# The first modulation columns in quarters instead of halves, with their matmuls inside the first projection

**Trace summary.** How to read it: one execution, slowest core, us unless ns; L and a number is a source line. 1 busy time by engine, 2 the same in 40 slices (tenths; PEclk the granted TensorE clock), 3 DMA queues, 4 the chain that set the end, 5 groups by cost and what they waited for, 6 DMA issues and landing times.

```text
span 994.0 us, 13267 instructions; the slowest of 8 cores (979.6 to 994.0 us)
## 1 busy us (share of the span) xinstructions
PE 928.4 (93%) x5049; PEld 747.1 (75%) x5049; DVE 638.4 (64%) x1110; ACT 428.1 (43%) x735; POOL 77.8 (8%) x122
## 2 busy tenths in 40 slices
PE   4879999998999899999999999999999999979996
PEld 3557657887766687777888888888897888867875
DVE  4436535325777788678877777332569844579977
ACT  5235523224667553222122321222446644467765
POOL 3001110000000001111111112000002101000000
PEclk9799999999999989999999999999999999999998
DMA  8988671103011536776777776332321731599994
GB/s 261 270 248 240 210 231 54 42 13 128 22 33 34 133 112 183 219 221 200 225 210 219 223 216 173 88 95 71 109 88 42 242 120 43 163 295 308 298 306 175
DMA packets 157753, 163.09 MB, mean 164 GB/s; under 512 B 9729, under 2 KB 134858, under 8 KB 157434
## 3 DMA queue, kind: packets, MB, share of 16 engines
q1 hardware_dynamic: 146706, 117.49, 40.1%
q0 software_dynamic: 10976, 44.76, 13.9%
q10 hardware_dynamic: 8, 0.00, 0.0%
HBM read 159.59 MB, written 2.63 MB: 163 GB/s over the span
## 4 chain that ended last, share of the span: by engine, by line
PE 73%; DVE 9%; DMA 8%; SPq 4%; ACT 3%; issue 3%; DVEq 0%; ACTq 0%
PE bank L1225 35%; PE bank L1187 11%; PE bank L1750 4%; PE bank L1289 3%; DMA late_raw<-in_w_mod 2%; SPq L911 2%; PE bank L1769 2%; PE bank L1362 2%; PE bank L1581 1%; PE bank L1494 1%; DMA wide<-in_w_mod 1%; PE bank L1514 1%; DVE late_acc L2416 1%; PE bank L1157 1%; ACT w_hi L1847 1%
## 5 line engine op out<-in xcount | busy, mean ns | idle before, releaser
L2380 DVE TENSOR_TENSOR w_lo<-raw,w_hi 128x1024 fp32r<-128x1024 f32 (+2 forms) x134 | 153.1, 1159 | 71.0 <-ACT w_hi L1847 70.6
L1225 PE MATMUL bank<-hs_hi,w_hi 128*128 128x512 f32 x416 | 165.2, 397 | 1.5 <-DVE hs_lo L2596 1.5
L1847 ACT ACTIVATE w_hi<-raw 128x1024 fp32r<-128x1024 f32 (+2 forms) x136 | 131.6, 987 | 76.0 <-DMA raw<-in_ffn_w_gu 65.5
L1225 PE MATMUL bank<-hs_lo,w_hi 128*128 128x512 f32 x416 | 162.1, 390 | 0.0
L1225 PE MATMUL bank<-hs_hi,w_lo 128*128 128x512 f32 x416 | 162.0, 389 | 0.0
L1187 PE MATMUL bank<-w_hi,hs_hi 128*128 128x256 f32 x320 | 97.7, 305 | 2.2 <-ACT z_b L1917 2.1
L1225 PEld LDWEIGHTS bank<-hs_hi,w_hi 128*128 128x128 f32 x416 | 78.1, 188 | 24.3 <-issue 5.1
L1187 PE MATMUL bank<-w_lo,hs_hi 128*128 128x256 f32 x320 | 91.8, 287 | 0.0
L1187 PE MATMUL bank<-w_hi,hs_lo 128*128 128x256 f32 x320 | 91.6, 286 | 0.0
L1225 PEld LDWEIGHTS bank<-hs_hi,w_lo 128*128 128x128 f32 x416 | 78.1, 188 | 16.6
L1225 PEld LDWEIGHTS bank<-hs_lo,w_hi 128*128 128x128 f32 x416 | 78.2, 188 | 15.1
(11 more groups left out here) (378 smaller groups left out, 1625.5 us busy)
## 6 DMA issues: line engine op xcount, KB each, us to landing
late_raw<-in_w_mod POOLq DMA_DIRECT2D x56, 512.0 KB, 5.3
raw<-in_ffn_w_gu SPq DMA_DIRECT2D x88, 256.0 KB, 4.1
piece_raw<-in_ffn_w_gu SPq DMA_DIRECT2D x88, 256.0 KB, 9.2
half_raw<-in_w_mod POOLq DMA_DIRECT2D x16, 768.0 KB, 5.7
piece_raw<-in_ffn_w_down SPq DMA_DIRECT2D x22, 512.0 KB, 9.7
wide<-in_w_mod SPq DMA_DIRECT2D x16, 512.0 KB, 11.3
raw<-in_ffn_w_down SPq DMA_DIRECT2D x32, 256.0 KB, 4.5
raw<-in_even_w_in SPq DMA_DIRECT2D x24, 256.0 KB, 7.2
```

Of the source, the lines that this page charges most:

```text
L1225: last = mm(out_of(u), wk[a], operand(o, k), start=(k == 0 and n == 0), stop=(k == u.ks - 1 and n == 2))
L1847: fn(hi, r, ACT.Copy).then_inc(hi_ready, 1)
L2380: v.tensor_tensor(lo, r, hi.bitcast(F32), ALU.subtract).then_inc(lo_ready, 1)
```

**Old kernel.**

- median of 3 runs: 997.96 us (997.33 to 1001.4)
- profiled execution: 995.7 us
- its span on the slowest core (core 5): 994.0 us
- spans of the 8 cores: 979.6 to 994.0 us
- granted TensorE clock of core 5, mean: 0.980
- TensorE (PE) busy: 928.4 us, 93%
- VectorE (DVE) busy: 638.4 us, 64%
- ScalarE (ACT) busy: 428.1 us, 43%
- HBM read: 159.59 MB, 163 GB/s over the span
- `wide<-in_w_mod`, 16 transfers of 512 KB: 11.3 us from issue to landing
- `half_raw<-in_w_mod`, 16 transfers of 768 KB: 5.7 us from issue to landing

**Reference program.**

```python
def modulate(h, shift, scale):
    return h * (1.0 + scale[:, None, :]) + shift[:, None, :]

for i in range(DEPTH):                                   # DEPTH = 2, D = 1024
    mod = jax.nn.silu(c) @ w_mod[i] + b_mod[i]           # c: [1, 1024], w_mod[i]: [1024, 6144]
    sh1, sc1, g1, sh2, sc2, g2 = jnp.split(mod, 6, axis=-1)
    h = modulate(rmsnorm(x, norm1_g[i]), sh1, sc1)
    mix = even_mixer(h, ...) if i % 2 == 0 else odd_mixer(h, ...)   # begins with h @ w_in
    x = x + g1[:, None, :] * mix
    h = modulate(rmsnorm(x, norm2_g[i]), sh2, sc2)
    x = x + g2[:, None, :] * swiglu(h, ffn_w_gu[i], ffn_w_down[i])
return rmsnorm(x, final_g)
```

**Patch.** The 2048 columns come in four quarters (shift and scale columns of 256 features each; a transfer, one 128-row block, is 256 KB instead of 512 KB). All columns of a later quarter are multiplied before the second slice of the running quarter, and the row is turned after that slice's first pass. `bqk0`'s weights come by rows of the inputs, 256 KB for a slice with all four units' columns, and are split one slice at a time, so that a slice's product waits for its own weights alone. Within a slice the matmuls go pass by pass over the units, high by high first, and each pass waits for its own operand; the last slice goes unit by unit as before. In the setup, the modulation matmuls come after all the turns of `x`. DVE scales two of the eight slices of `x` later. `half_raw` gets a third buffer, which waits for `lowrank0`, and the places of its matmuls in `bv0` move by one slot. `bv0`'s second unit is loaded after the copy of `x` to HBM.

```diff
@@ -62,6 +62,8 @@
 MODT = 6 * KD
 Y_PAIRS = (2, 3, 1, 0)
 MOD_FIRST = 2 * D
+QUARTERS = 4
+MOD_QUARTER = MOD_FIRST // QUARTERS
 MOD_HALF = 3 * D // 2
 HALF_COLS = MOD_HALF // 4
...
@@ -206,6 +208,10 @@
                            for name, dt, ring in (("raw", F32, R), ("w_lo", F32R, R), ("w_hi", F32R, W)))
 
         w_hi.append(at("w_hi2", Z, [P, 2 * SLOT], F32R))
+        bqk_raw = at("bqk_raw", R, [P, KD, 4 * P])
+        bqk_lo = at("bqk_lo", R, [P, KD, 4 * P], F32R)
+        bqk_hi = at("bqk_hi", W, [P, KD, 4 * P], F32R)
...
@@ -233,7 +239,7 @@
         rstd_wide = at("rstd_wide", Z + 78 * KB, [P, T])
 
 
-        half_raw = [at(f"half_raw{b}", Z + (9 + 6 * b) * KB, [P, MOD_HALF]) for b in range(2)]
+        half_raw = [at(f"half_raw{b}", Z + kb * KB, [P, MOD_HALF]) for b, kb in enumerate((9, 15, 40))]
         half_rows = at("half_rows", Z + 21 * KB, [P, HALF_COLS])
...
@@ -526,9 +530,22 @@
 
         MEANS_AFTER, ROWS_AFTER = 1, 2
         MEANS_AFTER, ROWS_AFTER = 1, 2
 
-        HALF_DONE = KD + 1
-        FIRST_DONE = 2 * HALF_DONE
-        HALVES = 2
+        QUARTER_DONE = KD + 1
+        FIRST_DONE = QUARTERS * QUARTER_DONE
+        LOW_SPLIT = 2
+
+        def start_split(k):
+
+            return k + (2 if k else 1)
+
+        def start_weights(k):
+
+            return [tensor[:, k, :] for tensor in (bqk_raw, bqk_hi, bqk_lo)]
+
+        def start_loaded(k):
+
+            return raw_loaded[phase["bqk0"][k % 4].first], 16 * (k // 4 + 1)
+        HALVES = QUARTERS
         BEFORE_ODD, ALL_NORMED = 2 * KD, KD
...
@@ -606,7 +623,7 @@
         halves_at = {}
         half_plan = [("use", m) for m in range(KD)] + [("turn", 0)] + [("use", KD + m) for m in range(KD)] + [("turn", 1)]
         half_places = [(name, n, slot) for name, n, slots in (
-            ("bv0", 0, (1, 3, 5, 7)), ("bv0", 1, (1, 3, 5, 7)),
+            ("bv0", 0, (3, 5, 7)), ("bv0", 1, (1, 3, 5, 6, 7)),
             ("aq0", 0, (0, 1)), ("aq0", 1, (0, 1)), ("aq0", 2, (0, 1)), ("aq0", 3, (0, 1)), ("ak0", 0, (0, 1))) for slot in slots]
         for (name, n, slot), step in zip(half_places, half_plan, strict=True):
...
@@ -919,20 +934,17 @@
             def first_mod_columns(a, k):
 
                 if a:
-                    sp.wait_ge(block_loaded[k], 16)
-                src = w["w_mod"][0, k * P:(k + 1) * P, 0:MOD_FIRST].rearrange("p (s h c) -> p s h c", s=2, h=2)[:, :, a, :]
-                sp.dma_start(wide[k][:, a * D:(a + 1) * D].rearrange("p (s c) -> p s c", s=2), src).then_inc(block_loaded[k], 16)
-
-            def bqk_halves(h):
-
-                src = rows(w["even_w_in"][0])
-                for u in phase["bqk0"]:
-                    c = 1536 + u.n * P
-                    k = slice(h * KD // 2, (h + 1) * KD // 2)
-                    dst = slot_of(raw, u).rearrange("p (k c) -> p k c", k=KD)[:, k, :]
-                    if h:
-                        sp.wait_ge(raw_loaded[u.first], 16)
-                    sp.dma_start(dst, src[:, k, c:c + P]).then_inc(raw_loaded[u.first], 16)
+                    sp.wait_ge(block_loaded[k], 16 * a)
+                src = w["w_mod"][0, k * P:(k + 1) * P, 0:MOD_FIRST].rearrange("p (s q c) -> p s q c", s=2, q=QUARTERS)[:, :, a, :]
+                sp.dma_start(wide[k][:, a * MOD_QUARTER:(a + 1) * MOD_QUARTER].rearrange("p (s c) -> p s c", s=2), src
+                             ).then_inc(block_loaded[k], 16)
+
+            def bqk_rows(k):
+
+                loaded, count = start_loaded(k)
+                if count > 16:
+                    sp.wait_ge(loaded, 16)
+                sp.dma_start(bqk_raw[:, k, :], w["even_w_in"][0, k * P:(k + 1) * P, 1536:2048]).then_inc(loaded, 16)
 
             for k in range(KD):
...
-            bqk_halves(0)
+            bqk_rows(0)
             columns("lowrank0", src, 3072, NARROW_E)
-            for k in range(KD):
-                first_mod_columns(1, k)
-            bqk_halves(1)
-            sp.wait_ge(mod_full, HALF_DONE + 2)
-            columns("bv0", src, 2048)
+            bqk_rows(1)
+            for a in range(1, QUARTERS):
+                for k in range(KD):
+                    first_mod_columns(a, k)
+                for k in (2 * a, 2 * a + 1):
+                    bqk_rows(k)
+            sp.wait_ge(mod_full, (QUARTERS - 1) * QUARTER_DONE + 2)
+            columns("bv0", src, 2048, only=phase["bv0"][0])
             sp.wait_ge(tr_free, KD)
             sp.dma_start(x_kept, x[:].rearrange("p k t -> p (k t)")).then_inc(x_spilled, 16)
+            columns("bv0", src, 2048, only=phase["bv0"][1])
             for dst, src_mask in masks:
                 sp.dma_start(dst, src_mask).then_inc(masks_loaded, 16)
...
@@ -1031,10 +1047,12 @@
             def half_loads():
                 for m in range(2 * KD):
                     c = MOD_FIRST + m // KD * MOD_HALF
-                    if m >= 2:
-                        pool.wait_ge(half_used, m - 1)
-                    pool.dma_start(half_raw[m % 2][:], w["w_mod"][0, m % KD * P:(m % KD + 1) * P, c:c + MOD_HALF]
-                                   ).then_inc(half_loaded[m % 2], 16)
+                    if m == 2:
+                        pool.wait_ge(group_full, phase["lowrank0"][0].g1)
+                    if m >= 3:
+                        pool.wait_ge(half_used, m - 2)
+                    pool.dma_start(half_raw[m % 3][:], w["w_mod"][0, m % KD * P:(m % KD + 1) * P, c:c + MOD_HALF]
+                                   ).then_inc(half_loaded[m % 3], 16)
 
             def mod_loads():
...
@@ -1122,19 +1140,18 @@
 
 
                 if a and k == 0:
-                    pe.wait_ge(row_taken, 1)
+                    pe.wait_ge(row_taken, a)
                 pe.wait_ge(block_loaded[k], 16 * (a + 1))
                 for c in range(4):
-                    last = mm(bank[4][32 * c:32 * c + 32, 0:UNIT], c_pad[:, k, :], wide[k][:, a * D + c * UNIT:a * D + (c + 1) * UNIT],
+                    last = mm(bank[4][32 * c:32 * c + 32, 0:P], c_pad[:, k, :],
+                              wide[k][:, a * MOD_QUARTER + c * P:a * MOD_QUARTER + (c + 1) * P],
                               start=(k == 0), stop=(k == KD - 1))
                 last.then_inc(mod_full, 1)
 
             def turn_rows(a):
 
                 pe.wait_ge(row_taken, a + 1)
-                for m in range(2 * a, 2 * a + 2):
-                    last = transpose(bank[5][:, m * P:(m + 1) * P], mod_row[:, m * P:(m + 1) * P], ident[:])
-                last.then_inc(mod_full, 1)
+                transpose(bank[5][:, a * P:(a + 1) * P], mod_row[:, a * P:(a + 1) * P], ident[:]).then_inc(mod_full, 1)
 
             def sum_mods(b):
...
@@ -1272,26 +1289,46 @@
                     if k == ROWS_AFTER:
                         norm_rows(n)
 
-            def start_units(h):
-
+            def start_units(q):
 
                 us = phase["bqk0"] + phase["lowrank0"]
-                for k in range(h * KD // 2, (h + 1) * KD // 2):
-                    pe.wait_ge(h_ready, k + 1)
-                    for u in us:
-                        if k % (KD // 2) == 0 and (h == 0 or u.name == "bqk0"):
-                            weights_split(u, h)
-                        if k == 0 and u.name == "lowrank0":
-                            pe.wait_ge(cols_done, 1)
-                        width = P if u.name == "bqk0" else NARROW_E
-                        wk = [slot_of(wt, u)[:, k * width:(k + 1) * width] for wt in (w_hi, w_lo)]
-                        for n, (a, o) in enumerate(((0, 0), (0, 1), (1, 0))):
-                            last = mm(out_of(u)[0:width, :], wk[a], (h_hi, h_lo)[o][:, k, :],
-                                      start=(k == 0 and n == 0), stop=(k == KD - 1 and n == 2))
-                        if k == KD - 1:
+                passes = (0, 0), (0, 1), (1, 0)
+
+                def product(u, k, n):
+
+                    a, o = passes[n]
+                    if u.name == "bqk0":
+                        out, wk = out_of(u), (bqk_hi, bqk_lo)[a][:, k, u.n * P:(u.n + 1) * P]
+                    else:
+                        out, wk = out_of(u)[0:NARROW_E, :], slot_of((w_hi, w_lo)[a], u)[:, k * NARROW_E:(k + 1) * NARROW_E]
+                    return mm(out, wk, (h_hi, h_lo)[o][:, k, :], start=(k == 0 and n == 0), stop=(k == KD - 1 and n == 2))
+
+                for k in (2 * q, 2 * q + 1):
+                    if k % 2 and q + 1 < QUARTERS:
+                        for j in range(KD):
+                            modulate_first(q + 1, j)
+                    pe.wait_ge(hi_ready, start_split(k))
+                    pe.wait_ge(h_hi_ready, k + 1)
+                    if k < KD - 1:
+                        for n in range(3):
+                            if n == 1 and k % 2 and q + 1 < QUARTERS:
+                                turn_rows(q + 1)
+                            if n == 1:
+                                pe.wait_ge(h_ready, k + 1)
+                            if n == 2:
```

(150 more changed lines are left out.)

4 lines of the change are left out of this document (1 added, 3 removed).

**Outcome.** The kernel now needs 1.1% more time.

The changed kernel takes 1010.14 us in the median of 8 runs (1004.4 to 1017.49), the kernel before 997.48 us in 8 runs beside it. The ratio is 1.0111, with a 95% interval of 1.0064 to 1.0157: about 11 us slower, where 990.5 us was forecast. In some executions of any of these kernels the cores of one die run at a lower granted clock and take some per cent longer; the ratios leave these executions out, the medians are over all. The profiled execution of the changed kernel took 1010.85 us, with a span of 1009.1 us on core 4.

What follows compares the result with a forecast made beforehand. DMA was taken to bound the path until the first projection starts at 31.70 us, then TensorE to 71.07 us; -7.4 - 2.5 + 2.5 + 0.5 was called -7 to -8 us, giving 990.5 us, range 985 to 997.

Steps and rivals of the forecast that it cites:

- The saving at the start: At the first projection: -7.4 - 2.5 + 2.5 + 0.5, called -7 to -8 us.
- 7.4 us gained: Before the first products: a quarter of the columns needed, not a half; 2.1 MB saved at 284 GB/s, 7.4 us.
- the wait in the middle: At the second half's start: TensorE's wait on DVE, 2.9 us, goes; 2.5 us of it counted as gain.
- more numerous column matmuls: Between the first projection's products: 24 column steps, each half as wide, instead of 8; +2.5 us counted.
- a wait on columns: In each quarter: TensorE just keeps up with DMA, so no new wait or about a microsecond; +0.5 us counted.
- one quarter's steps: Column steps within one quarter of the first projection: 2.3 us of TensorE time, beside 7.2 us.
- All later loads wait for slots that these products free, so the shift should reach the end nearly whole: After the first projection: the -7 to -8 us should carry nearly whole to the kernel's end.
- the bytes of each quarter against the rate: First projection: a quarter's 2.1 MB columns and 0.5 MB weights take 9.2 us; TensorE needs 7.2 + 2.3 us.
- The rival named: In the quarters: column waits, products at clock 0.50, 13.7 us lost against 7.5 won, 1004 us; slower by over 0.5%: 0.08.

**Why the prediction was wrong.**

The forecast was 990.5 us, 7 to 8 us faster; the change took 1010.14 us against 997.48 us, a ratio of 1.0111 (1.0064 to 1.0157).

**The main cause.** The change makes TensorE earlier and the transfers behind the first projection later, and these share one set of DMA engines. In program order, the loads of the next unit (`bv0`) and the copy of x to HBM stand behind a wait for the first two column blocks of the last part. With halves, TensorE multiplied those blocks behind the first slice (by 35.6 us on core 4), long enough before SyncE came to the wait, and the loads were issued at 40.6 us, the copy at 46.6. With quarters, they come behind five of the eight slices; the loads are issued at 51.5 us and the copy at 52.5, while the DMA share is 0.57 and 0.48 (core 4, 45 to 55 us; 0.97 and 1.05 before). From 36 to 60 us each core moved 229 to 268 GB/s, where it had been 300 to 309. Then everything falls due at once: the copy, `bv0`, `aq0` and the next modulation part, half_raw. DVE and ACT split `aq0`'s weights ahead of the first gate step, the first work of DVE on the decay gates, so the gates start at 93.9 and not at 83.3 us (means of eight cores). TensorE waits 6.5 us for them, 3.5 for the release z_b, which now stands behind the copy's landing, and 3.4 for half_raw, where it had been 0, 2.1 and 1.2.

Two runs carry this. The kernel before with only that wait moved later, and no quarters, took 1.0118 times its own time (1.0072 to 1.0165), with the gates at 93.2 us. So late loads alone cost as much; but there they were later than in the change (in the mean over the cores the copy by 8.0 us and `bv0` by 10.5, in the change by 4.8 and 8.1), and TensorE paid at half_raw (6.9 us) and not at the gates (0), so that the two costs are equal is partly chance. The changed kernel with the copy of x issued early and the fourth and later parts of half_raw held until `aq0`'s weights had landed took 1.0024 times (0.9977 to 1.0070), with the gates at 85.2 us. `bv0`'s loads were still late in it (first issue at 49.6 us in the mean, 42.1 before), so the loss can be taken back without them; how much each of the late loads costs was not separated.

**The saving at the start: the sum came true, in part by luck.** Four terms were forecast: 7.4 us gained, for 2.1 MB fewer ahead of the first product, and 2.5 us for the wait in the middle; 2.5 us lost to more numerous column matmuls and 0.5 us to a wait on columns. They add up to 6.9 us, called 7 to 8. The first projection's last product ended at 62.1 and not at 69.4 us, 7.3 us earlier in the mean, but between 4.1 and 10.4 us on the single cores. On core 5, whose rows the forecast used, the first product started at 25.1 and not at 31.7 us, 6.6 us earlier. The middle's wait of 2.9 us is gone. Eight column steps take 1.88 us, so 24 take 5.6 against 3.8, 1.8 more. (For one quarter's steps the forecast had put 2.3 us; its own terms give 2.1, and 1.9 was measured.) The waits on columns are 1.9 us and not 0.5. And one gain had no term: the first slice's products, which had run at the low clock for 5.90 us, now take 3.7.

**"All later loads wait for slots that these products free, so the shift should reach the end nearly whole": this step failed.** The loads of `bv0` and the copy do not wait for the products; they wait for a column matmul whose place the change moved back by four slices, and that wait stood in the diff. The next weights, `aq0`, do wait for the products and were issued earlier (60.7 and not 65.4 us on core 4), but only into a queue that was behind. Before, 60 to 65 us was a stretch of nearly idle DMA on core 4 (share 0.28): the engines had all but caught up by the time the first projection ended. The forecast counted the bytes of each quarter against the rate, but not those that have to land between the projection's end and the gates. Nothing of the 7.3 us reached the end; between the projection's last product and the last matmul on half_raw 17.2 us were lost, 11.5 of them as waits of TensorE.

**What the earlier TensorE asked for.** Each use of a part of half_raw releases the load of the next. With the change alone this hardly came earlier, as the first parts wait for the copy to land: by 80 us three or four parts had been issued on each core, as before. Because the gates were late, six (4.72 MB, core 4) went over the queue ahead of them and not three (2.36 MB). With the copy of x issued early, and nothing else, four to six had been issued by 80 us, the gates stayed at 95.0 us, and the ratio was 1.0120: the filled hole was used up by parts that overtook `aq0`. The hold of the fourth part alone did little too (1.0076, gates 93.4 us). Of these, only both together moved the gates, by 8.7 us. The third buffer is not guilty: with two buffers the ratio is 1.0103. That the gates stood behind the splits of `aq0` was tried as well: on top of the early copy, with the first gate steps put ahead of those splits, the gates started at 79.3 us and the ratio was 1.0069, as TensorE then waited 7.8 us for a later step of ACT.

The Trainium skill ("DMA: Bandwidth & Descriptors", Queues, rings and completion order) says that each DMA engine goes round-robin over the queues that have work for it, packet by packet. By that, a load from GpSimd's queue is not held behind weights that SyncE's queue has already been given. The trace agrees in that both queues were served side by side: from 60 to 100 us, 4.72 and 4.94 MB went over the two queues of core 4, nearly half each. The turns themselves are not seen in these rows, which count 864 packets on the one and 7812 on the other.

**The rival named: wrong place.** The strongest way to a slower end was put into the quarters, as products at the low clock that wait for columns, 1004 us. There the clock was 1.00 on core 5 (12 to 36 us, where it had been 0.90 and 0.50). Three cores show a little of the rival: behind waits on columns of 1.8 to 2.9 us, the clock of cores 0, 2 and 4 was 0.75 to 0.81 from 30 to 36 us. Most of the low clock came later, behind the new waits: on core 4, 95 to 100 us show TensorE busy for 0.78 of 5 us at a granted clock of 0.50, which is 1.2 GHz, and 100 to 105 us 0.53. From 60 to 160 us the granted clock was 0.90 in the mean over the cores, and 0.98 before. Of the 17.2 us lost between the two marks 5.7 are not waits, and the same matmuls at this lower clock are the likely part of them. The Trainium skill's page "TensorE: Matmul & The Clock Gate" (HAM oscillation) tells the same: waits for DMA let the array's clock fall, and the work after them starts at half rate. Here the wait was for the gates, and through them for a load.

**Even repaired, no gain.** With early copy and hold, the first projection ends 7.9 us earlier than before (61.5), yet the gates start 1.9 us later (85.2) and the time is equal within its interval. That the bytes ahead of the gates bound this stretch, at a DMA share of 0.84 to 1.02 from 60 to 90 us on core 4, fits it; whether another order of transfers could gain there is open.

**What to carry to other kernels.**

When a producer's work is moved behind other products, look for every transfer whose wait counts that work, and not only for its direct consumer: here one `wait_ge` delayed the next unit's loads by 8 us in the mean over the cores (11 on core 4), and a delay of the same kind put alone into the kernel before cost 1.2%. Before counting an earlier start as a gain, add up the bytes that must land before the next wait, those that an earlier consumer will ask for included, and see whether the DMA engines were idle there. If two queues feed the same stretch, hold the one that is not needed first; speeding up either alone may only let the other overtake.

**What was not expected of the hardware.**

- A transfer's issue itself can stall: on core 4 of the changed kernel, the chain of waits shows SyncE 9.01 us in the issue of one 256 KB load, and `raw` loads issued from 45 to 130 us took 367 ns at least, 522 in the median and 9012 at most. In the kernel before the longest was 2847 ns (40 to 130 us; median 680), and 3578 ns at 31 to 39 us, where the engines were full. The long issues stand where earlier transfers were still under way; that these are their cause is a reading and was not tried.
- The same 2 MB copy took 16.4 us from issue to landing before and 13.6 us after the change on core 4, so the lateness is one of issue, not of a slower transfer.
- The DMA engines moved 183 GB/s at a share of 0.81 from 60 to 70 us on core 4 after the change, and 299 GB/s at 0.98 from 80 to 90 us. A busy share alone does not tell the rate.
